# Expert outputs of a decoder layer summed by token onto h in SBUF, instead of transposed in a buffer of their own

## The edit

h stays in `h_tok` throughout. The gathered tokens and `yslot` move into the place of `yT`, which is gone with its clearing. The scatter swaps its operands: `gate_slot` is the stationary one and `yslot` the moving one, so that the parts come out as tokens by 512 columns, twelve of them (three token tiles by four column blocks), and VectorE adds them onto `h_tok`. The store of h before the first quad, its reload and the transposes at the end are dropped; each token tile is stored when its parts of the last quad are added. The skipped pass is rewritten in the same way, and its gate and up loads follow the ring's order of rows.

```diff
-        xgT = view(TOK, KC, P)
-        yslot = view(TOK + 2 * D, D)
+        xgT = view(YT, KC, P)
+        yslot = view(YT + KC * P, D)
...
+        PARTS = [(t, c) for t in range(3) for c in range(4)]
+        NPART = len(PARTS)
...
 # SyncE
-            for t, (t0, n) in enumerate(TILES):
-                sp.dma_start(y_tok_d[t], h_tok[0:n, t, :]).then_inc(h_out, 16)
             for g in range(3, GROUPS):
                 sp.wait_ge(units_used, g - 2)
                 load_group(0, g)
             with sp.Fori(0, QUADS - 1) as i:
                 ring_loads(i + 1)
-            sp.wait_ge(h_out, 48)
-            for t, (t0, n) in enumerate(TILES):
-                sp.dma_start(h_back[0:n, t, :], y_tok_d[t]).then_inc(h_again, 16)
...
             for t, (t0, n) in enumerate(TILES):
-                sp.wait_ge(y_done, 4 * t + 4)
-                sp.dma_start(y_tok_d[t], h_back[0:n, t, :]).then_inc(h_out, 16)
-            sp.wait_ge(h_out, 96)
+                sp.wait_ge(part_added, (QUADS - 1) * NPART + 4 * t + 4)
+                sp.dma_start(y_tok_d[t], h_tok[0:n, t, :]).then_inc(h_out, 16)
+            sp.wait_ge(h_out, 48)
...
 # ScalarE
-            act.wait_ge(h_out, 48)
             with act.Fori(0, QUADS) as p:
                 pair_act(p)
...
 # VectorE
-                for n in range(KC):
-                    dve.wait_ge(part_filled, p * KC + (n + 1))
-                    dve.tensor_tensor(yT[:, n, :], yT[:, n, :], PS[:, 2 + n % 4, 0:T], ALU.add).then_inc(part_added, 1)
+                for n, (t, c) in enumerate(PARTS):
+                    w = TILES[t][1]
+                    o = h_tok[0:w, t, c * 512:(c + 1) * 512]
+                    dve.wait_ge(part_filled, p * NPART + (n + 1))
+                    dve.tensor_tensor(o, o, PS[0:w, 2 + n % 4, :], ALU.add).then_inc(part_added, 1)
...
-            dve.wait_ge(h_out, 48)
             gathered_out(0)
-            dve.memset(yT, 0.0).then_inc(moe_prep, 1)
-            dve.wait_ge(moe_prep, 3)
...
-            dve.wait_ge(h_again, 48)
...
-            for t, (t0, w) in enumerate(TILES):
-                for c in range(4):
-                    f = 4 * t + c
-                    dve.wait_ge(yt_filled, f + 1)
-                    o = h_back[0:w, t, c * 512:(c + 1) * 512]
-                    dve.tensor_tensor(o, o, PS[0:w, f % 2, :], ALU.add).then_inc(y_done, 1)
...
 # TensorE
-                for n in range(KC):
-                    if n % 4 == 0:
-                        if (n // 4) % 2 == 0:
-                            pe.wait_ge(yst_act, p * 2 + (n // 8 + 1))
-                        else:
-                            pe.wait_ge(yst_dve, p * 2 + (n // 8 + 1))
+                for n, (t, c) in enumerate(PARTS):
+                    if t == 0:
+                        pe.wait_ge((yst_act, yst_dve)[c % 2], p * 2 + (c // 2 + 1))
                     if n >= 4:
-                        pe.wait_ge(part_added, p * KC + (n - 3))
-                    last = pe.matmul(PS[:, 2 + n % 4, 0:T], yslot[:, n * P:(n + 1) * P], gate_slot[:, :], start=True, stop=True)
-                    last.then_inc(part_filled, 1)
+                        pe.wait_ge(part_added, p * NPART + (n - 3))
+                    t0, w = TILES[t]
+                    pe.matmul(PS[0:w, 2 + n % 4, :], gate_slot[:, t0:t0 + w], yslot[:, c * 512:(c + 1) * 512],
+                              start=True, stop=True).then_inc(part_filled, 1)
...
-            for t, (t0, w) in enumerate(TILES):
-                for c in range(4):
-                    f = 4 * t + c
-                    if f >= 2:
-                        pe.wait_ge(y_done, f - 1)
-                    for a in range(4):
-                        last = pe.transpose(PS[0:w, f % 2, a * P:(a + 1) * P], yT[:, 4 * c + a, t0:t0 + w], ident[:, :])
-                    last.then_inc(yt_filled, 1)
```

More of the change, by code:

```diff
@@ L60, in build @@
     w_out_d = w_out[0].rearrange("(k p) n -> p k n", p=P)
-    w_gate_d = w_gate_e[0].rearrange("e (k p) n -> e p k n", p=P)
-    w_up_d = w_up_e[0].rearrange("e (k p) n -> e p k n", p=P)
     w_gate_r = w_gate_e[0].rearrange("e (q p k) n -> e q p k n", q=4, p=P)
@@ L200, in by_quarter @@
             return a.rearrange("t (q k p) -> t q k p", q=4, p=P)
-        h_back = view(HSC, 3, D)
-        yT = view(YT, KC, T)
-        xgT = view(TOK, KC, P)
-        yslot = view(TOK + 2 * D, D)
+        xgT = view(YT, KC, P)
+        yslot = view(YT + KC * P, D)
         hT = view(FREE, FB, P)
@@ L239, in build @@
         overflow = sb("overflow", [P, 1], i32)
[L242 to L245, removed]
+        g_xnT = view(YT, KC, T)
+        g_hT = view(HSC, FB, T)
+        gbc = view(HSC + FB * T, T)
         gcol = view(FREE, 3, P)
@@ L250, in build @@
         wd_u = [whole[n].rearrange("p (k n) -> p k n", k=FB) for n in (4, 5)]
+        PARTS = [(t, c) for t in range(3) for c in range(4)]
+        GPARTS = [(u, t, c) for u in range(2) for t in range(3) for c in range(2)]
+        NPART = len(PARTS)
+        assert NPART == len(GPARTS)
         HTF = [(t, c, 4) for t in range(2) for c in range(0, KC, 4)] + [(2, 0, KC)]
@@ L619, in expert_loads @@
                         sp.wait_ge(mg_filled, e * 4 + (2 * c - 2))
-                    sp.dma_start(wg_u[c], w_gate_d[ds(e, 1), :, :, cols].rearrange("e p k n -> p (e k) n")).then_inc(unit_in[2 * c], 16)
+                    for q in range(4):
+                        sp.dma_start(wg_u[c][:, 4 * q:4 * q + 4, :],
+                                     w_gate_r[ds(e, 1), q, :, :, cols].rearrange("e p k n -> p (e k) n")).then_inc(unit_in[2 * c], 16)
                     if not first:
                         sp.wait_ge(mu_filled, e * 4 + (2 * c - 2))
-                    sp.dma_start(wu_u[c], w_up_d[ds(e, 1), :, :, cols].rearrange("e p k n -> p (e k) n")).then_inc(unit_in[2 * c + 1], 16)
+                    for q in range(4):
+                        sp.dma_start(wu_u[c][:, 4 * q:4 * q + 4, :],
+                                     w_up_r[ds(e, 1), q, :, :, cols].rearrange("e p k n -> p (e k) n")).then_inc(unit_in[2 * c + 1], 16)
                 for c in range(2):
@@ L626, in expert_loads @@
                     if not first:
-                        sp.wait_ge(md_filled, e * 16 + (8 * c - 7))
+                        sp.wait_ge(md_filled, e * NPART + (6 * c - 5))
                     sp.dma_start(wd_u[c], w_down_d[ds(e, 1), :, :, cols].rearrange("e p k n -> p (e k) n")).then_inc(unit_in[4 + c], 16)
@@ L636, in _ @@
                     expert_loads(e + 1)
+                sp.wait_ge(part_added, (QUADS + NE) * NPART)
             for t, (t0, n) in enumerate(TILES):
-                sp.wait_ge(y_done, 4 * t + 4)
-                sp.dma_start(y_tok_d[t], h_back[0:n, t, :]).then_inc(h_out, 16)
-            sp.wait_ge(h_out, 96)
+                sp.wait_ge(part_added, (QUADS - 1) * NPART + 4 * t + 4)
+                sp.dma_start(y_tok_d[t], h_tok[0:n, t, :]).then_inc(h_out, 16)
+            sp.wait_ge(h_out, 48)
         @block.gpsimd
@@ L1476, in _ @@
             with dve.If(n_past > 0):
-                dve.wait_ge(part_added, QUADS * KC)
-                for t, (t0, w) in enumerate(TILES):
-                    dve.tensor_scalar(g_scaled[0:w, t, :], h_back[0:w, t, :], rstd[0:w, 5 + t:6 + t], None, ALU.mult).then_inc(h_scl, 1)
+                dve.wait_ge(part_added, QUADS * NPART)
                 for f in range(HT_FILLS):
@@ L1484, in _ @@
                     dve.tensor_tensor(g_xnT[:, c:c + m, t0:t0 + w], ht_out(f),
-                                      G_FFN[:, c:c + m].rearrange("p (c a) -> p c a", a=1).to_broadcast([P, m, w]),
+                                      g_ffn_r[:, c:c + m].rearrange("p (c a) -> p c a", a=1).to_broadcast([P, m, w]),
                                       ALU.mult).then_inc(ht_drained, 1)
@@ L1498, in _ @@
                         dve.wait_ge(hs_done, e * 4 + (j + 2))
-                        dve.wait_ge(md_filled, e * 16 + 1)
+                        dve.wait_ge(md_filled, e * NPART + 1)
                         dve.tensor_tensor(g_hT[:, j, :], g_hS[:, j % 2, :], gbc[:, :], ALU.mult).then_inc(pair_hT, 1)
-                    for n in range(KC):
-                        dve.wait_ge(md_filled, e * 16 + (n + 2))
-                        dve.tensor_tensor(yT[:, n, :], yT[:, n, :], PS[:, 4 + n % 2, 0:T], ALU.add).then_inc(part_added, 1)
-            for t, (t0, w) in enumerate(TILES):
-                for c in range(4):
-                    f = 4 * t + c
-                    dve.wait_ge(yt_filled, f + 1)
-                    o = h_back[0:w, t, c * 512:(c + 1) * 512]
-                    dve.tensor_tensor(o, o, PS[0:w, f % 2, :], ALU.add).then_inc(y_done, 1)
+                    for n, (u, t, c) in enumerate(GPARTS):
+                        w = TILES[t][1]
+                        o = h_tok[0:w, t, u * 1024 + c * 512:u * 1024 + (c + 1) * 512]
+                        dve.wait_ge(md_filled, e * NPART + (n + 2))
```

(26 more changed lines are left out.)

## The program it belongs to

```python
h = x + merge_heads(fox_o, hgrn_o, hg, mem_o, g_hgrn_out, w_out)
# hier_moe(rms_norm(h)): top-1 group, top-2 experts in it
xb = x_pad[tok]                                             # tokens of one expert
y_e = (silu(xb @ w_gate[e]) * (xb @ w_up[e])) @ w_down[e]   # 2048x512, 2048x512, 512x2048
y = h + zeros.at[slot_tok].add(y_e * slot_gate)
```

## Where the time went without the edit

| | before |
|---|---|
| median of 3 runs | 2019.74 us (2017.09 to 2020.29) |
| the profiled execution | 2015.53 us |
| its span | 2013.9 us |
| TensorE busy | 1594.0 us (79%) |
| VectorE busy | 439.5 us (22%) |
| ScalarE busy | 238.9 us (12%) |
| mean granted TensorE clock | 0.879 |
| DMA in the last 19 of 40 slices | 9 tenths or more but for the last, 421 to 422 GB/s |
| share of TensorE, DMA and VectorE in the chain that ended last | 51%, 37%, 4% |

### Profiler output for the unedited kernel

How to read it: one execution, slowest core, us unless ns; L and a number is a source line. 1 busy time by engine, 2 the same in 40 slices (tenths; PEclk the granted TensorE clock), 3 DMA queues, 4 the chain that set the end, 5 groups by cost and what they waited for, 6 DMA issues and landing times.

```text
span 2013.9 us, 25494 instructions
## 1 busy us (share of the span) xinstructions
PE 1594.0 (79%) x10013; PEld 952.8 (47%) x10013; DVE 439.5 (22%) x1206; ACT 238.9 (12%) x534; POOL 77.2 (4%) x140
## 2 busy tenths in 40 slices
PE   5999999999989788799965767667576666757666
PEld 4777777767556555477741413232132322313213
DVE  2200166645134233201140200102011010200103
ACT  3000110110232333201130000000000000000000
POOL 1000000012000111100000000000000000000000
PEclk9999999999976999999977878878788887888778
DMA  6444332334012788772549999999999999999995
GB/s 220 142 147 150 125 125 65 122 100 147 13 58 109 238 296 298 270 220 94 199 161 422 422 421 421 421 422 422 422 422 422 422 422 422 422 422 422 422 422 224
DMA packets 141090, 559.68 MB, mean 278 GB/s; under 512 B 16707, under 2 KB 72068, under 8 KB 90180
## 3 DMA queue, kind: packets, MB, share of 16 engines
q1 hardware_dynamic: 132756, 522.55, 65.7%
q0 software_dynamic: 8272, 36.25, 5.4%
HBM read 547.68 MB, written 11.08 MB: 277 GB/s over the span
## 4 chain that ended last, share of the span: by engine, by line
PE 51%; DMA 37%; DVE 4%; issue 3%; ACT 2%; SPq 2%; POOL 0%; POOLq 0%; DVEq 0%; ACTq 0%
PE PS L1537 19%; DMA arena<-in_w_up_e_dram 17%; DMA arena<-in_w_down_e_dram 10%; DMA arena<-in_w_gate_e_dram 8%; PE PS L1905 6%; PE PS L1956 6%; PE PS L1986 3%; SPq L575 2%; PE PS L1844 2%; PE PS L1793 2%; PE PS L1578 1%; PE PS L1940 1%; PE PS L1815 1%; DMA arena<-in_cache_mem_v_dram 1%; PE PS L1713 1%
## 5 line engine op out<-in xcount | busy, mean ns | idle before, releaser
L1956 PE MATMUL PS<-arena 128*32 128x512 f32 x2048 | 338.5, 822 | 228.1 <-DMA arena<-in_w_up_e_dram 130.9
L1537 PE MATMUL PS<-arena 128*128 128x288 f32 (+1 forms) x1728 | 434.2, 407 | 3.4 <-DVE arena L1021 1.1
L1537 PEld LDWEIGHTS PS<-arena 128*128 128x128 f32 x1728 | 327.7, 192 | 95.7 <-issue 12.9
L1956 PEld LDWEIGHTS PS<-arena 128*32 128x32 f32 x2048 | 77.6, 144 | 484.1 <-issue 205.7
L1986 PE MATMUL PS<-arena 128*32 128x512 f32 x1024 | 148.5, 738 | 84.3 <-DMA arena<-in_w_down_e_dram 84.3
L1905 PE MATMUL PS<-arena 128*128 128x288 f32 x512 | 128.1, 409 | 0.4 <-DVE arena L1291 0.4
L1986 PEld LDWEIGHTS PS<-arena 128*32 128x32 f32 x1024 | 36.5, 131 | 190.0 <-DMA arena<-in_w_down_e_dram 97.9
L1446 DVE TENSOR_TENSOR arena<-arena,PS 128x512 f32<-128x512 f32 x8 | 5.5, 687 | 543.8 <-PE PS L1956 543.8
L1905 PEld LDWEIGHTS PS<-arena 128*128 128x128 f32 x512 | 96.0, 190 | 31.5 <-issue 5.5
L1940 PEld LDWEIGHTS PS<-arena 128*128 128x128 f32 x768 | 88.9, 195 | 7.4 <-issue 5.9
L1940 PE MATMUL PS<-arena 128*128 128x128 f32 x768 | 91.0, 280 | 1.4 <-DVE arena L1420 1.4
(11 more groups left out here) (334 smaller groups left out, 1291.0 us busy)
## 6 DMA issues: line engine op xcount, KB each, us to landing
arena<-in_w_gate_e_dram SPq DMA_DIRECT2D x128, 1024.0 KB, 18.8
arena<-in_w_up_e_dram SPq DMA_DIRECT2D x128, 1024.0 KB, 19.8
arena<-in_w_down_e_dram SPq DMA_DIRECT2D x128, 1024.0 KB, 19.0
arena<-in_w_in_dram SPq DMA_DIRECT2D x14, 3072.0 KB, 10.8
arena<-in_cache_fox_k_dram SPq DMA_DIRECT2D x64, 384.0 KB, 6.4
arena<-in_cache_fox_v_dram POOLq DMA_DIRECT2D x64, 384.0 KB, 4.3
arena<-in_w_out_dram SPq DMA_DIRECT2D x8, 2048.0 KB, 8.5
arena<-in_w_mem_kv_dram SPq DMA_DIRECT2D x2, 3072.0 KB, 17.5
```

The costliest lines, as they stand in the source:

```text
L1537: last = pe.matmul(PS[0:m, bank, 0:w], wt[:, k, c:c + m], rhs[:, k, :], start=(k == 0), stop=(k == KC - 1))
L1956: last = pe.matmul(PS[x * SLOTS:(x + 1) * SLOTS, which, :], xgT[:, kk, x * SLOTS:(x + 1) * SLOTS], wt[:, k, :], start=(kk == 0), stop=(kk ...
```

## Timing with the edit

New time over old: 0.9963, so close to no change.

| | before | changed |
|---|---|---|
| median of 7 runs | 2018.7 us (2014.33 to 2020.29) | 2010.24 us (2007.85 to 2013.2) |
| ratio | | 0.9963, 95% interval 0.9951 to 0.9975 |
| the profiled execution, its span | 2015.53 us, 2013.9 us | 2007.85 us, 2006.3 us |
| written to HBM | 11.08 MB | 8.72 MB |

The kernel became 0.37% faster, about 7.5 us (0.0037 x 2018.7), where 12.7 us had been forecast; the interval of the ratio allows 5.0 to 9.9 us. The two medians by themselves lie 8.5 us apart, and the two profiled spans 7.6 us.

The account below looks back on a forecast made before the run. The weight stream was taken to bound the kernel from about 1056 us on. The exposed end gives 12.3 us, boundaries almost nothing, tests and reload about cancel with a little left over: 2007 us, 0.6% faster, range 2003 to 2011.

Parts of the forecast that it names:

- the strongest way to slower: At the seven quad boundaries, longer parts delay the ring's refill: 18 us come, 12.3 go, 2026 us; slower 0.03.
- The early store of h: Before the first quad, where DMA queues are half idle: dropping this store is worth about nothing.
- little left over: At the end: overflow tests add 1 or 2 us, dropping h's reload saves 1 or 2; these about cancel.
- the sum: At the end: parts 10.6 us, last add 0.7, last store 3.0, so 2001.6 instead of 2013.9, 12.3 us less.

Follow-up runs that it names:

- a second pair of traces: Both kernels run once more, unaltered: changed 2010.66 us median of 7 runs, ratio 0.9958; before 2014.82 us in one run.

## Review

### Why the prediction was right in direction and too large

What it said, step by step, and what was measured (spans and stretches are of the two profiled executions, 2013.9 us before and 2006.3 us changed):

- *The weight stream bounds the kernel from 1056 us on, and the longer parts (the matmuls that scatter the expert outputs back to tokens) in the first seven quads cost almost nothing.* Right. From the first expert matmul to the last weights it took 933.55 us before and 933.43 us after, though the parts grew from 8.0 to 10.3 us. With these parts done twice, 72 us of matmuls more, the stream grew by only 23.5 us: 7 us more at each boundary between quads were hidden. So the strongest way to slower, 18 us for a weight ring refilled too late, was not there.
- *Parts of 512 columns take 0.89 us each, 10.6 us in all, and the last add 0.7 us.* Right: 10.63 and 0.67 us.
- *The early store of h is free.* Right. With the store and the reload of h put back alone, the kernel took 2009.31 us, 0.9948 of the kernel before (0.9928 to 0.9967), against 0.9963 and 0.9958 without them, and TensorE entered the first quad 2.49 us after the count of overflows, against 2.48 without them.
- *The reload of h may have delayed the last weights by 1 or 2 us, which about cancels the 1 or 2 us that the tests of the overflow count add at the end, with a little left over.* This step failed, on its first half. The last weights landed 24.6 us after their issue before, after, and with the reload put back: there was nothing to give. The second half was real, and nothing stood against it. In the changed kernel TensorE's branch over the skipped pass (the one for tokens beyond the slots), 3.95 us long, ends 2.0 us after the store. With the pass and its tests out, the stretch from the last weights to the end shrank from 21.9 to 19.7 us, and it ended 3.0 us after the last add, as the sum had it. So the end gave 10.1 us where 12.3 were counted, the sum being built on a store of 3.0 us as the last thing.
- *All that stands ahead of the experts is unchanged.* The sum took this for granted. The stages ahead took 2.6 us longer in the changed kernel's trace, and 3.3 us longer in a second pair of traces. They are the same instructions; TensorE's granted clock was at 1.2 GHz for 102.4 us of the first 1000 in both changed traces, and for 99.0 and 95.6 us in the two of before; at half the clock that is an estimated 1.7 us of the 2.6 and 3.4 of the 3.3. So this term, put at nothing, failed too. 10.1 us less at the end and 2.6 us more ahead are the 7.6 us between the spans.

Of the 12.7 us that were forecast 5.2 did not come: 2.2 for the test at the end, 2.6 ahead of the experts, and 0.4 for the "little left over" of the reload. This is the account of the two profiled executions. That the median gain, 7.5 us, is as large is no proof of the same split, as its interval of 5.0 to 9.9 us all but reaches the 10.1 us of the end alone.

The main cause of the measured gain is the end behind the last weights: 32.0 us before, 21.9 us changed, by these steps.

| us from the use of the last weights | before | changed |
|---|---|---|
| last down matmuls | 5.3 | 5.3 |
| parts and last add | 8.5 | 11.3 |
| load and test of the count ahead of the transposes | 4.5 | gone |
| transposes and adds | 10.7 | gone |
| last store and common end | 3.0 | 3.2 |
| TensorE's branch beyond the store | none | 2.0 |

Taking out the pass on both sides shows what share is the transposes' own. The kernel before then needs 26.3 us from the last weights to the end and the changed one 19.7, a gain of 6.6 us. The other 3.5 us are the test: before, it stood in the middle of the chain and cost 5.7 us, as it also let TensorE fall to 1.2 GHz for the first transposes; changed, it stands at the end, beside the store, and costs 2.2 us. The forecast counted the 5.0 us of idle time before the first transpose as gained without saying what filled them.

The long branch is TensorE's alone: 3.58 and 3.52 us in the two traces of the kernel before, 3.95 and 4.17 us in two of the changed kernel, while VectorE's branch over its share of the same pass took 0.06 us, and ScalarE's and SyncE's 0.05. The Trainium skill, "Advanced Engine Details and Errata", Control Flow Timing, gives about 108 ns for a compare-and-branch, near VectorE's value and far from TensorE's. The Trainium skill, "Runtime: NRT & Kernel Launch", Instruction fetch mechanics, says that a taken branch to a target outside the two pages at hand has to fetch that page by DMA before execution goes on. The traces agree in kind: within TensorE's branch one packet of 16 KB moved on an instruction queue, 1.1 to 1.3 us long, in each of these four traces (in the changed kernel at 2003.34 us, for 1.17), and the changed kernel without the pass has none in its last 20 us. It fills only a third of the branch, and such a packet also moved during the transposes of the kernel before without the pass, so that the fetch is what fills these 4 us is not shown.

Open stays why the clock fell more often in the changed kernel's early stages. Its variant with the parts done twice had 99.0 us at 1.2 GHz there and the one with the round trip 109.2, with the same work ahead of the experts, so it does vary from run to run. Yet all five traces of the changed kernel and its variants start the experts later (1049.3 to 1054.3 us) than all three of the kernel before and its variant without the pass (1046.9 to 1048.4). So a hand of the change in it is not refuted, and no run shows how it would act.

### What to carry to other kernels

In a kernel bound by its weight stream, work can be moved from the exposed end into the stream at no price, as long as it fits the slack: find that slack by doubling the work once in a trial kernel, rather than guess at it. When a chain at the end is shortened, ask what will be last next; a branch or a test that ran beside the old chain, or hid in it, may now set the end, so count each engine's exit and not only the data's. A gain of some us in a kernel of 2000 should be read by stages of the trace, with the granted clock beside them, since the whole time wanders by as much.

### What the runs showed of the hardware that had not been expected

- A taken branch of TensorE over the body of the skipped pass cost 3.5 to 4.2 us in the two traces of the kernel before and the two of the changed one; the same branch on VectorE, ScalarE and SyncE cost 0.05 to 0.06 us.
- 5.0 us without a matmul were followed by transposes at a granted clock of 0.50, in the first 4 us at least, which cost another 1.2 us in transposes; with the test in between taken out the clock stayed at 1.00.
- In eight traces with the same instructions ahead of the experts, the experts started 1046.9 to 1054.3 us in. TensorE's granted clock was at 1.2 GHz for 95.6 to 109.2 us of the first 1000, in stretches that came at different places. Half of that difference is 6.8 us, an estimate of what it costs; in the five traces of the changed kernel and its variants it explains the spread of 5.0 us to within 0.3.
- A reload of 2.36 MB queued right behind the last weights did not move their landing (24.62 against 24.59 us).
